# Fourier mixing placed inside the attention stage, and three small changes in the projection stage, of a two-layer encoder trunk

## The diff under test

- Stage F is gone as a stage. Its three steps are pieces of stage M of the same layer: step 1 (now 32 products over 64 rows at a time, two halves in one) in slots 3 to 17, step 2 (64 items of two products) in slots 24 to 46, step 3 (32 items of four products) in slots 46 to 62. They use pA and pB in turn. VectorE copies every result out of PSUM, and makes the squares and scales of step 3, for which ScalarE made some before.
- The buffers of the Fourier step share their room in SBUF with w_d, yT, wr, h2T and others, so the loads of these (w_down among them) wait for slot 68, when the last y_f is stored. w_down is loaded in slots 68 to 78 and no longer in stage P.
- In layer 0, 32 weight casts are issued in stage P, from its first tile on (24 before, from the ninth), and 18 in slots 20 to 54 of stage M (26 before, in stage F).
- In stage P, ScalarE copies v to V (VectorE before), u has three buffers (two before), and VectorE sums the squares of q and k ahead of the layernorm of v.

```diff
-    c["f1"] = _bf(np.concatenate([np.cos(ang), -np.sin(ang)], 1))
+    F1 = np.concatenate([np.cos(ang), -np.sin(ang)], 1)
+    f1 = np.zeros((64, 128))
+    f1[0:32, 0:64] = F1
+    f1[32:64, 64:128] = F1
+    c["f1"] = _bf(f1)
...
-                ug = ring(2, "ug", [128, 256], F32)
...
                         if 1 <= t <= NT:
                             u = t - 1
                             e.wait_ge(ya_done.h, ya_done(u + 1))
-                            e.tensor_tensor(out=ys[u % 3][:], in0=ys[u % 3][:], in1=ug[u % 2][:], op=ALU.mult).then_inc(ym_done.h, 1)
+                            e.tensor_tensor(out=ys[u % 3][:], in0=ys[u % 3][:], in1=ug[u % 3][:], op=ALU.mult).then_inc(ym_done.h, 1)
                         if t < NT:
...
-                        if t < 11:
-                            e.dma_start(out=w_d[:, 2 * t:2 * t + 2, :],
-                                        in_=T["w_down"][l, t * 256:(t + 1) * 256, :].rearrange("(k p) n -> p k n", p=128)
-                                        ).then_inc(wd_land.h, 16)
-                        if l == 0 and 8 <= t < NT:
-                            cast(e, l, t - 8)
+                        if l == 0 and t < NT:
+                            cast(e, l, t)
                     for k2 in range(4):
                         e.wait_ge(w_land[k2].h, 16)
-                    e.wait_ge(wd_land.h, 16 * 11)
                 def act_front(e, t):
                     e.wait_ge(x_land[t % 3].h, x_land[t % 3](16 * (t // 3 + 1)))
...
                         e.wait_ge(z_done.h, z_done(3 * t + 1))
-                        if t >= 2:
-                            e.wait_ge(ym_done.h, ym_done(t - 1))
-                        e.activation(out=ug[s][:], in_=pz[s][0][:, 256:512], func=AF.Gelu_apprx_tanh, scale=rs).then_inc(gu_done.h, 1)
+                        if t >= 3:
+                            e.wait_ge(ym_done.h, ym_done(t - 2))
+                        e.activation(out=ug[t % 3][:], in_=pz[s][0][:, 256:512], func=AF.Gelu_apprx_tanh, scale=rs).then_inc(gu_done.h, 1)
...
+                        e.wait_ge(q2_done.h, q2_done(t + 1))
+                        if t == 0:
+                            e.wait_ge(v_ones.h, v_ones(1))
+                        e.activation(out=v_pair(V[:, t, :]), in_=pz[s][2][:, 384:512].rearrange("p (k d) -> p k d", k=2),
+                                     func=AF.Copy, scale=rs).then_inc(vc_done.h, 1)
...
-                        e.tensor_scalar(out=v_pair(V[:, t, :]),
-                                        in0=pz[s][2][:, 384:512].rearrange("p (k d) -> p k d", k=2),
-                                        scalar1=rs, scalar2=None, op0=ALU.mult).then_inc(vc_done.h, 1)
...
                         e.wait_ge(rope_done.h, rope_done(t + 1))
                         e.tensor_tensor(out=qa[s][:], in0=qa[s][:], in1=qb[s][:], op=ALU.add).then_inc(qc_done.h, 1)
+                        e.wait_ge(qq_done.h, qq_done(t + 1))
+                        if t >= 2:
+                            e.wait_ge(q_root.h, q_root(t - 1))
+                        e.tensor_reduce(out=qss[s][:], in_=qk3(qq[s][:]), axis=AX.X, op=ALU.add).then_inc(qss_done.h, 1)
                         e.wait_ge(r_root.h, root_of(t))
                         if t >= 2:
                             e.wait_ge(vnb_done.h, vnb_done(t - 1))
                         e.tensor_scalar(out=vn[s][:], in0=vg[s][:], scalar1=ms[s][:, 0:1], scalar2=rt[t % 4][:, 0:1],
                                         op0=ALU.subtract, op1=ALU.mult).then_inc(vn_done.h, 1)
-                        e.wait_ge(qq_done.h, qq_done(t + 1))
-                        if t >= 2:
-                            e.wait_ge(q_root.h, q_root(t - 1))
-                        e.tensor_reduce(out=qss[s][:], in_=qk3(qq[s][:]), axis=AX.X, op=ALU.add).then_inc(qss_done.h, 1)
...
-        def stage_F(l):
...
+                yield 3, 17, [("1", n, 0, 0) for n in range(32)]
+                yield 24, 46, [("2", n, 0, 0) for n in range(64)]
+                yield 46, 62, [("3", n, 0, 0) for n in range(32)]
                 yield 73, 74, [("r", 0, 0, 0)]
                 yield 74, 86, o_tile(0, 0) + o_tile(0, 1) + o_tile(0, 2) + o_tile(0, 3)
                 yield 96, 128 + LAG, gate_up(0)
...
             NSLOT = 64 * (NB + 1) + LAG + 19
             pieces = [[] for _ in range(NSLOT)]
...
-            bank_a = [it for it in order if it[0] in "rgo" or (it[0] == "d" and it[3] == 0)]
-            bank_b = [it for it in order if it[0] in "uo" or (it[0] == "d" and it[3] == 1)]
+            bank_a = [it for it in order if it[0] in "rgo" or (it[0] in "123" and it[1] % 2 == 0) or (it[0] == "d" and it[3] == 0)]
+            bank_b = [it for it in order if it[0] in "uo" or (it[0] in "123" and it[1] % 2 == 1) or (it[0] == "d" and it[3] == 1)]
...
+                with contextlib.ExitStack() as fst:
+                    f1 = sb("f1", [64, 128], BF16, fst)
+                    f2 = sb("f2", [128, 32, 3, 128], BF16, fst)
+                    f3 = sb("f3", [128, 2, 128], BF16, fst)
+                    xin = [sb("xin%d" % i, [64, 2048], BF16, fst) for i in range(2)]
+                    t1s = [sb("t1s%d" % i, [128, 2048], BF16, fst) for i in range(2)]
+                    T2 = sb("T2", [128, 64, 256], BF16, fst)
+                    GT = sb("GT", [128, 2, 2, S], BF16, fst)
+                    gmf = sb("gmf", [128, 256], F32, fst)
+                    yf = [sb("yf%d" % i, [128, 256], F32, fst) for i in range(8)]
+                    fjunk = sb("fjunk", [128, 256], F32, fst)
+                    fss = [sb("fss%d" % i, [128, 1], F32, fst) for i in range(8)]
+                    frs = [sb("frs%d" % i, [128, 1], F32, fst) for i in range(8)]
+                    yfb = [sb("yfb%d" % i, [128, 256], BF16, fst) for i in range(4)]
+                w_d = sb("w_d", [128, NFF, D], BF16, st)
                 yT = sb("yT", [128, 4, 512], BF16, st)
-                yTa = [sb("yTa%d" % i, [128, 4, 512], BF16, st) for i in range(2)]
...
+                def load_xin(e, ci):
+
+                    if ci >= 2:
+                        e.wait_ge(c1_done.h, c1_done(4 * (ci - 1)))
+                    for h in range(2):
+                        c0 = 16384 * h + 2048 * ci
+                        e.dma_start(out=xin[ci % 2][32 * h:32 * h + 32, :], in_=xflat[:, c0:c0 + 2048]).then_inc(xin_land[ci % 2].h, 16)
+
+                def store_t1(e, ci):
+                    for it in (("1", 4 * ci + 2, 0, 0), ("1", 4 * ci + 3, 0, 0)):
+                        free_of(e, it)
+                    for h in range(2):
+                        c0 = 16384 * h + 2048 * ci
+                        e.dma_start(out=tflat[:, c0:c0 + 2048], in_=t1s[ci % 2][64 * h:64 * h + 64, :]).then_inc(t1_out[ci % 2].h, 16)
+
+                def free_of(e, it):
+
+                    if it[1] % 2 == 0:
+                        e.wait_ge(a_free.h, a_free(nth_a[it] + 1))
+                    else:
+                        e.wait_ge(b_free.h, b_free(nth_b[it] + 1))
+
+                def fourier_stored(e):
+                    for b in range(4):
+                        e.wait_ge(yf_out[b].h, yf_out[b](128))
+
+                yv = y_d.rearrange("(kp kt) c -> kt kp c", kt=32)
+
                 def sync_slot(e, s):
+                    for it in ended[s]:
+                        if it[0] == "1" and it[1] % 4 == 3:
+                            ci = it[1] // 4
+                            if ci + 2 < 8:
+                                load_xin(e, ci + 2)
+                            store_t1(e, ci)
+                    for it in ended[s - 4] if s >= 4 else []:
+                        if it[0] == "3":
+                            t = it[1]
+                            e.wait_ge(yf_done.h, yf_done(t + 1))
+                            e.dma_start(out=yv[t, :, 0:256], in_=yfb[t % 4][:]).then_inc(yf_out[t % 4].h, 16)
+                    if s == 68:
+                        fourier_stored(e)
+                        for n in range(NW):
+                            e.wait_ge(cast_done.h, 16 * 50 * (l + 1))
+                            load_chunk(e, n)
+                        load_yT(e, 0)
+                        load_xo(e, 0)
+                        load_xo(e, 1)
...
                     e.dma_start(out=gma[0:64, :], in_=T["g_mix"][l, 512:768].rearrange("(j p) -> p j", p=64),
                                 allow_slow_non_contiguous=True).then_inc(gma_land.h, 16)
                     load_q(e, 0)
+                    e.dma_start(out=f1[:], in_=T["f1"]).then_inc(ftab_land.h, 16)
+                    load_xin(e, 0)
+                    load_xin(e, 1)
                     load_q(e, 1)
-                    load_yT(e, 0)
+                    e.dma_start(out=f2[:], in_=T["f2"]).then_inc(ftab_land.h, 16)
+                    e.dma_start(out=f3[:], in_=T["f3"]).then_inc(ftab_land.h, 16)
+                    e.dma_start(out=gmf[:], in_=pbcast(T["g_mix"][l, 0:256])).then_inc(ftab_land.h, 16)
```

(147 more changed lines are left out.)

149 lines of the change are left out of this document (removed).

## The program it belongs to

```python
h = rmsnorm(x, g_pre_mix)                       # x: 4096 x 1024
z = h @ w_in                                    # 1024 x 1536
y_f = real(fft2(z[:, :256] as 4 groups of 64))  # over positions and group channels
u, v = gelu(z[:, 256:512]), gelu(z[:, 512:768])
y_s = u * (w_s @ layernorm(v) + b)              # per 128-position chunk and head
y_a = gqa_attention(q, k, v)                    # 8 q heads, 2 kv heads, head_dim 64, rope
m = concat(rmsnorm(y_f), rmsnorm(y_s), rmsnorm(y_a)) @ w_out
x = x + rmsnorm(m)
f = (silu(h2 @ w_gate) * (h2 @ w_up)) @ w_down  # h2 = rmsnorm(x), width 2816
x = x + rmsnorm(f)
```

## The kernel as it stood

| | us |
|---|---|
| median of 3 runs | 5036.39 (5005.06, 5036.39, 5356.04) |
| the profiled execution, its own time | 4998.12 |
| its span on the slowest core | 4996.5 |
| spans of the 8 cores | 4974.6 to 4996.5 |
| busy: PE, ACT, DVE, POOL | 4261.4, 2759.9, 2286.9, 1186.2 |

### Its profile

The page is one execution under the profiler, slowest core; times in us unless marked ns, Lnnn a source line. Parts: engine busy times, 40 slices in busy tenths (PEclk is TensorE's granted clock), DMA queues, the critical chain, the costliest instruction groups (busy, mean ns, idle before and its releaser), DMA issues. The chain is left out here.

```text
span 4996.5 us, 71233 instructions; the slowest of 8 cores (4974.6 to 4996.5 us)
## 1 busy us (share of the span) xinstructions
PE 4261.4 (85%) x20224; PEld 1620.6 (32%) x20224; DVE 2286.9 (46%) x3438; ACT 2759.9 (55%) x3686; POOL 1186.2 (24%) x1258
## 2 busy tenths in 40 slices
PE   5653588999999999999857555899999999999988
PEld 2221222333333333333323212233333333333333
DVE  5762134454444445354348722434454435454443
ACT  3431496666666666664125426866666666666621
POOL 4762201122221203031147501112020202021221
PEclk9875599999999999999978857999999999999999
DMA  8979204253534444342467442033333323242433
GB/s 163 167 137 135 72 5 116 84 140 81 147 103 122 116 108 123 100 131 85 139 148 162 129 79 72 17 120 96 114 107 100 115 88 123 72 135 72 131 118 106
DMA packets 469845, 547.59 MB, mean 110 GB/s; under 512 B 325600, under 2 KB 360416, under 8 KB 467168
## 3 DMA queue, kind: packets, MB, share of 16 engines
q1 hardware_dynamic: 365248, 489.54, 33.4%
q0 software_dynamic: 104224, 53.49, 9.3%
HBM read 436.76 MB, written 125.83 MB: 113 GB/s over the span
## 5 line engine op out<-in xcount | busy, mean ns | idle before, releaser
L1066 ACT ACTIVATE s_pt<-p_psS 128x1024 bf16<-128x1024 f32 x2048 | 1977.2, 1021 | 1075.5 <-PE p_psS L1013 1075.2
L1026 PE MATMUL p_psO<-s_pt,s_V 128*128 128x512 bf16 x4096 | 1064.3, 383 | 4.4 <-ACT s_pt L1066 2.6
L992 PE MATMUL p_pA<-s_h2T,s_wr 128*128 128x512 bf16 x2816 | 708.2, 382 | 55.8 <-DMA s_h2T<-s_h 44.6
L1013 PE MATMUL p_psS<-s_q,s_kT 64*128 64x512 bf16 x4096 | 652.8, 385 | 92.9 <-ACT s_pt L1066 58.2
L992 PE MATMUL p_pB<-s_h2T,s_wr 128*128 128x512 bf16 x2816 | 704.9, 381 | 2.7 <-DVE s_aT L1130 2.7
L1124 DVE SCALAR_TENSOR_TENSOR s_sg<-s_sg,p_pA 128x512 f32<-128x512 f32 x352 | 242.1, 688 | 861.0 <-ACT s_sg L1057 860.5
L1026 PEld LDWEIGHTS p_psO<-s_pt,s_V 128*128 128x128 bf16 x4096 | 388.7, 98 | 497.3 <-issue 59.6
L456 PE MATMUL p_pz<-s_w_in,s_xT 128*128 128x512 bf16 x1536 | 391.6, 418 | 181.5 <-DMA s_xT<-s_xb 181.2
L1171 POOL TENSOR_TENSOR s_sqa<-s_y 128x512 f32<-128x512 f32 x48 | 51.3, 1070 | 1695.6 <-DVE s_y L1091 1695.6
L992 PEld LDWEIGHTS p_pA<-s_h2T,s_wr 128*128 128x128 bf16 x2816 | 252.1, 98 | 455.0 <-issue 201.4
L992 PEld LDWEIGHTS p_pB<-s_h2T,s_wr 128*128 128x128 bf16 x2816 | 257.0, 98 | 385.4 <-issue 114.4
(11 more groups left out here) (103 smaller groups left out, 3864.4 us busy)
## 6 DMA issues: line engine op xcount, KB each, us to landing
s_wr<-wgu_d SPq DMA_DIRECT2D x352, 512.0 KB, 3.7
s_wr<-wo_d SPq DMA_DIRECT2D x64, 512.0 KB, 3.3
out<-s_xo SPq DMA_DIRECT2D x64, 512.0 KB, 3.1
s_xd<-out SPq DMA_DIRECT2D x64, 512.0 KB, 3.7
out<-s_xd SPq DMA_DIRECT2D x64, 512.0 KB, 2.7
s_xs<-x SPq DMA_DIRECT2D x32, 512.0 KB, 5.4
s_xo<-x SPq DMA_DIRECT2D x32, 512.0 KB, 4.9
s_xs<-out SPq DMA_DIRECT2D x32, 512.0 KB, 4.1
```

The costliest lines, as they stand in the source:

```text
L992: mm = e.matmul(out=(pA if kind == "g" else pB)[:], lhsT=w[:, col:col + 128], rhs=h2T[:, m, :], start=(m == 0), stop=(m == 7))
L1013: mm = e.matmul(out=psS[k % 2][:, e_ * 512:(e_ + 1) * 512], lhsT=kT[64 * e_:64 * e_ + 64, kt * 128:(kt + 1) * 128], rhs=q[b % 2][64 * e_:6 ...
L1026: mm = e.matmul(out=psO[:, e_ * 512:(e_ + 1) * 512], lhsT=V[:, kt, 64 * e_:64 * e_ + 128], rhs=pt[k % 4][:, e_ * 512:(e_ + 1) * 512], star ...
L1066: e.activation(out=pt[k % 4][:], in_=psS[k % 2][:], func=AF.Exp, scale=0.125).then_inc(p_done.h, 1)
```

## Timing with the edit

Faster: a run takes 4.2% less time than it did.

The kernel after took 4801.49 us at its best, the kernel before 5005.06 us; the ratio is 0.9577 (95% interval 0.9509 to 0.9645). The medians over all executions, 4951.8 and 5196.22 us, hold some in which one die ran at a lower clock and are not used here. The profiled executions have spans of 4799.9 and 4996.5 us, so 196.6 us went.

The account below looks back on a forecast made before the run. TensorE was not seen as the limit: stage F waits for transfers, VectorE and GpSimd; attention runs near ScalarE's pace. Net of F -240, stage P -30 and -40: -310 from about 5010, so 4700 us, between 4590 and 4820.

Parts of the forecast that it names:

- What was taken away: Both Fourier stages ahead of the attention, removed: 211 us in layer 1 and 250 in layer 0, 461 us in all.
- Step 1 and the gather: Attention slots before step 2: 84 us of step 1 behind f2, 47 us allowed, so TensorE stalls about 45 us a layer.
- Steps 2 and 3: Inside the attention slots: step 3 runs some 20 us over, from VectorE's work, and step 2 with two banks some 15.
- The loads at slot 68: Weight ring, yT and w_down start together at slot 68 for a product at slot 74: about 20 us a layer.
- The list of suspects: The weight ring, yT and w_down, starting together at slot 68, named as the source of about 20 us.
- Layer 0's later casts: Weight casts issued later in layer 0: 20 us more given back.
- Stage P: Layer 1, bound by VectorE, loses the v copy and most of a wait: -30 us; layer 0, held by transfers: -40.

## Review

### Why the prediction was wrong in size and right in direction

The prediction said 4700 us, between 4590 and 4820, from about 5010 before: a gain of 310 us. The kernel after took 4801 us, near the upper end of that range, and the spans fell by 196.6 us, from 4996.5 to 4799.9. The direction and the mechanism held; the gain was two thirds of the forecast. The step that failed is the price of the Fourier step's transfers inside the attention: TensorE's stall in step 1 and its gather was put at 45 us a layer, and 69 were measured. That is 48 of the 113 us by which the gain fell short; the rest is 24 in the stage that was taken away, 24 in stage P, some 16 at the loads behind slot 68 and the slots that follow them, and small terms.

**The main cause of what was measured.** The Fourier stage of its own, between the last projection matmul and the first exponential of the attention, shrank from 267 and 228 us to 30 and 28 us, 437 us in both layers. But 281 us came back inside the attention's slots. About half of them, 144 us, are waits for transfers: TensorE takes its work in order, the Fourier pieces and the first output projection stand ahead of score products that were ready, and the attention waited with them. With all Fourier transfers left out but the tables, the first two input chunks and the final stores, slots 3 to 46 (steps 1 and 2) took 127 us a layer, where the kernel after has 174 and 169 and the kernel before 86; these transfers thus cost 89 us in the two layers (the whole span fell by 77.5). With the transposed load of the output projection's input put ahead of the weight chunks, slots 73 to 80 took 21 and 20 us, not 49 and 47, against 19 before the change; that is 55 us. Of the rest some 32 us are the wait for tables and gains ahead of the first piece, and most of the others the Fourier work itself: the pieces' products, and copies through two PSUM banks.

**What was taken away** was put at 461 us (211 and 250); the trace gives 437. The kernel after still spends 30 and 28 us between the last projection matmul and the first exponential, 17 of them in layer 1 waiting for the load of q.

**Step 1 and the gather: the step that failed most.** The prediction said that TensorE would stall about 45 us a layer before step 2, from 84 us of step 1 in the old stage, f2 ahead of it, and 47 us that the list allows. Slots 3 to 17 alone grew by 57 and 48 us, and the wait for T2 added some 17 and 16: 138 us in all, against 90. Three things show in their place. TensorE and VectorE waited for all tables and gains before the first item, not only for f1 (that slot was 17 to 20 us long). The input and the room for step 1's results cost 27 to 28 us a layer in the slots after it: by the medians slots 4 to 17 took 60 and 59 us, and 32 with the Fourier transfers left out. The queues stayed full there: with the wait for tables taken away altogether, 13 to 16 us of it vanished in its own slot and only 5 to 6 us of the stretch. And the end of step 1 is a chain of latencies, with little moved in its second half: the last store took 13 us to land, one half of the gather 8 us, and the other went out only then, 8.65 us after the first, and took 8 us more. The DMA share was 0.29 in the last 20 us. Only 14.3 us of that chain were covered by slots 17 to 24.

**Steps 2 and 3** were put at 15 and 20 us a layer over the attention's pace. Measured were 19.5 (with the transfers left out, where no wait for T2 is mixed in) and 17. Here the reasoning agrees with the traces: VectorE busy for 17.55 to 18.84 of 20 us in step 3, and in step 2 a wait of 0.46 us in each slot for a bank being copied.

**The loads at slot 68** were put at 20 us a layer; the stretch grew by 34 and 32 us, of which the next 16 slots gave 6 and 3 back. The list of suspects was right, the size was not: the transposed load stood behind five 512 KB chunks while eleven loads of w_down ran on another queue, and took 44.4 us to land. With it put first it took 11.5 us. With w_down moved to slots 96 to 106 it took 8.5 us behind the same chunks, and the wait was gone as well, but slots 96 to 136 grew by 11 and 17 us. So it needed both.

**Layer 0's later casts** were put at 20 us; layer 0's stage M got back only 11 us more than layer 1's.

**Stage P** was put at -70 us: 30 in layer 1, from VectorE's v copy and its wait, and 40 in layer 0, from the transfers. The trace has -45.5. In layer 1 the 23 us are near the 30, but that is luck: with only the changes inside stage P the kernel took 0.9984 (0.9971 to 0.9997) of the time before, and layer 1's stage P 253.7 us against 258.3 (medians of the cores), where the kernel after has 235.5. VectorE lost 0.34 us of copy and some 0.5 us of wait a tile, but a 128x128 multiply became 0.47 us longer, as it now met a multiply of GpSimd. The other 18 us are put down to w_down, which is no longer loaded in this stage: it is the only thing in which the programs of layer 1's stage P differ, and some 14 of the 18 lie in the 11 tiles in which it was loaded. Whether it acts by the transfers or by GpSimd's time to issue them was not tried. In layer 0 the gain was 16 us by the same medians, not 40; w_down and the place of the casts changed together there, and were not separated.

What stays open is how much of step 1's length is the rate of the gather, and why the last of the sixteen gather loads goes out only when the one before it has landed. While the gather and the stores ran, the queues were 0.98 busy and moved 123 GB/s; while f2 came they moved 231 GB/s at 0.99. No kernel changed the form of those transfers.

### What to carry to other kernels

Work put beside a stage is free only if nothing in it can stop the engine that takes both in order: for each piece, ask which load, store or copy it waits for, and whether the slots before it are long enough for the whole chain, latency by latency, and not for the bytes alone. When a load moves, look at who stands behind it in its queue and who runs beside it: moving w_down won about 18 us in layer 1 where it left, and helped to cost 55 in both layers where it came. A small operation taken off a full engine may be paid back when the next one runs into work of another engine: here a multiply grew from 0.29 to 0.81 us.

### What the runs showed of the hardware

- The same VectorE multiply (128x128, bf16 from two f32 inputs) took 0.29 us while GpSimd raised a 128x10 tile to a power throughout it (62 of 64 times in the kernel before), and 0.80 to 0.82 us where GpSimd's 128x256 f32 multiply of two SBUF inputs ran until 0.66 us into it (55 times in the kernel after); the mean in layer 1 went from 290 to 807 ns. One other that met such a multiply took 0.28 us. In the Trainium skill, "SBUF — State Buffer", Terms, VectorE and GpSimd arbitrate for a shared port pair that is held for the full instruction, so that the loser blocks. The 0.81 us agree with a block of about half a microsecond; the 0.29 us beside the power operation show that not every GpSimd instruction blocks.
- A transposed load (DMA) of 512 positions took 44.4 us to land behind five 512 KB loads with the casting w_down loads running on another queue, 8.5 us behind the same five without w_down, and 11.5 us ahead of them with w_down running. The wait for it stopped TensorE for 30 us, in which its granted clock fell from 1.00 to 0.50, that is from 2.4 to 1.2 GHz; between 3010 and 3020 us it was 0.85, in the next 10 us 1.00 again.
- The two halves of the last gather chunk, issued by GpSimd right after each other in the program, went out 8.65 us apart at the end of step 1, and 7.85 us of it is shown as waiting for nothing, with a DMA share of 0.29. The second went out 0.49 us after the first had landed, in both layers and on all 8 cores; the halves of the chunks before went out 0.8 to 0.95 us apart.
